# A fused two-block kernel: expert weights made ready earlier, gate exponentials between slabs, rotary partners on VectorE

## The chip, the cores and the metric

The kernel runs on one core of a Trainium2 chip. The metric is device time in microseconds of one execution, as the median of several. Times inside the kernel come from one profiled execution.

## The reference, cut to what matters

Two transformer blocks follow each other on 256 tokens of width 2048. The first has rotary positions on q and k of its first attention; the second ends in a layer that selects 16 of 16384 experts per head and token.

```python
def rope_1d(x, pos):
    ...
    x1, x2 = x[..., :half], x[..., half:]          # half = 16 of 32 features
    return jnp.concatenate([x1 * cos - x2 * sin, x2 * cos + x1 * sin], axis=-1)

def peer_ffn(h, wq, keys, u, v):
    ...
        s = jnp.einsum('thpc,hpnc->thpn', q, keys)
        sv, si = lax.top_k(s, PEER_TOPK)
        ...
        top_s, top_j = lax.top_k(cand, PEER_TOPK)
        eid = jnp.take_along_axis(cid, top_j, axis=-1)
        gate = jax.nn.softmax(top_s.astype(jnp.float32), axis=-1)
        ue = jnp.take(u, eid, axis=0)
        act = jax.nn.gelu(jnp.einsum('thkd,td->thk', ue, xt).astype(jnp.float32), approximate=False)
        ve = jnp.take(v, eid, axis=0)
        return jnp.einsum('thk,thkd->td', (gate * act).astype(xt.dtype), ve)
```

## The kernel before

Every weight matrix is streamed in slabs of 128x1024 f32 (512 KB). SyncE loads them into a ring of four, `raw` (line 132); the load of a slab waits until the slab four places earlier is split. ScalarE rounds each slab in two halves into `w_hi` (`round_slab`, line 147), VectorE takes the rest into `w_lo` (`split_slab`, line 154), both double buffered, and TensorE forms three products per tile from the rounded and the rest parts (`mm3`, lines 163 to 165). A half is rounded when TensorE is through with the same half two slabs before. The semaphores `multiplied`, `hi_ready` and `lo_ready` count halves. All engines run in the order of their code.

The projections of q and k (`opening`). Eight heads' queries are formed, two slabs each. ScalarE copies each result to `staged_q` (line 709), two buffers; six key heads are already in `staged_k` and two more follow. The rotation needs for each feature its partner 16 places away. TensorE makes it by a product with a permutation matrix (`permute`, line 600), in three groups of four and two groups of two, placed between slabs. VectorE then multiplies by cosine, multiplies the permuted part by sine and adds (`rope`, lines 822 to 825). It does one `rope` after each split, and pieces of another sum, line 815, later in the same stage.

The expert layer. The layer is dense: TensorE forms the scores of all 16384 experts, as 128 "experts" of 128 rows, each with two slabs of `u`, slabs m0 to m0 + 255. For the first 34 a score is three products per tile, then ScalarE applies Gelu into `wt` (line 2316). From the 35th on (`wide`) a product of 512 columns, line 2230, takes both parts of h, ScalarE copies the low half out (line 2342), VectorE adds it (`add_low`, line 2511), and ScalarE applies Gelu to that sum one expert later (line 2347). Beside the first 34, VectorE lists the 16 best of each head in ten steps, with the splits between them. After four heads and again after all eight, ScalarE takes the exponentials of the gates (`gate_exp`, line 2321), with a table load before and one after it (line 2322). VectorE finishes places and gates (`finish`). GpSimd then scatters the gates to memory, reads them back in pairs of rows and multiplies them onto `wt` (`weigh`, line 2155).

Then the 256 slabs of `v` follow, slabs v0 to v0 + 255, two for each row of `wt`. That row is rounded into `wj_hi` (line 2286) and split into `wj_lo` (line 2289) by `split_weights`, ahead of the two slabs that it meets. When `u` is done, GpSimd loads `hb` (2 MB) and two parameter rows (1 MB each).

## Time and profile before

| what | value |
|---|---|
| median of 3 runs | 2833.4 us |
| lowest and highest run | 2830.87 and 2835.53 us |
| the profiled execution | 2828.53 us |
| its span, first to last instruction | 2826.8 us |
| its mean granted TensorE clock | 0.992 |
| TensorE busy, share of span | 97% |
| VectorE, ScalarE, GpSimd busy | 61%, 48%, 21% |

Times of single rows are microseconds from the start of the span. In a timeline a row gives start, duration, engine, line and operation; "x4" says that four follow each other closely and the duration is that of all. The bracket gives the idle time before the row and the operation that ended it. The granted clock is a share of full speed: 1.00 is 2.4 GHz and 0.50 is 1.2 GHz.

### The profile page before, as it was taken

To read this page: it belongs to the slowest core of one execution; us is meant where nothing else is said; L and a number is where in the kernel's file an instruction comes from. 1 tells how busy PE (TensorE), PEld (TensorE's weight loads), DVE (VectorE), ACT (ScalarE), POOL (GpSimd) and SP (SyncE) were. 2 spreads that over 40 slices of the span, in tenths; PEclk is the share of its full clock that TensorE was granted. 3 is DMA by queue.
4 is the path that set the end of the run, shared out by engine and by line. 5 is a ranking of instruction groups with operands and counts; after the bars stand their busy time and mean duration, and the time that the engine had idled before them with its cause. 6 is when DMAs were issued, how large, how long until landed. Compare 5 with 4: busy or idle time off the path is not lost.

```text
span 2826.8 us, 49871 instructions
## 1 busy us (share of the span) xinstructions
PE 2742.5 (97%) x15744; PEld 2359.6 (83%) x15744; DVE 1712.2 (61%) x3265; ACT 1348.0 (48%) x2556; POOL 601.6 (21%) x503
## 2 busy tenths in 40 slices
PE   7999999999989999999999999999999999999997
PEld 5798768877779889979999888888888888888886
DVE  4456573335674567768887655555556766666666
ACT  4332463225554454544444555555555555555553
POOL 0001010100000000000004877778712111111110
PEclk9999999999999999999999999999999999999998
DMA  9857534473555555556556777777777666666674
GB/s 383 324 160 258 167 78 138 142 287 99 187 181 182 161 177 166 166 177 194 167 182 172 180 190 187 192 189 190 187 243 235 218 216 219 215 219 215 217 242 142
DMA packets 185444, 554.46 MB, mean 196 GB/s; under 512 B 54064, under 2 KB 54112, under 8 KB 181264
## 3 DMA queue, kind: packets, MB, share of 16 engines
q1 hardware_dynamic: 133776, 485.83, 54.2%
q0 software_dynamic: 51584, 67.53, 9.5%
q8 instruction: 50, 0.82, 0.1%
q14 instruction: 34, 0.28, 0.0%
HBM read 532.17 MB, written 21.10 MB: 196 GB/s over the span
## 4 chain that ended last, share of the span: by engine, by line
PE 52%; DVE 1%; ACT 0%; DMA 0%; issue 0%; ACTq 0%; DVEq 0%; SPq 0%
PE PS L2230 12%; PE PS L163 11%; PE PS L164 11%; PE PS L165 11%; PE PS L2232 6%; DMA raw<-in_v 0%; DVE w_lo L154 0%; PE PS L2201 0%; DVE hb L2569 0%; DVE stats L2544 0%; DVE hb L2541 0%; DVE hb L2567 0%; PE PS L257 0%; ACT w_hi L147 0%; ACT L2322 0%
## 5 line engine op out<-in xcount | busy, mean ns | idle before, releaser
L154 DVE TENSOR_TENSOR w_lo<-raw,w_hi 128x512 fp32r<-128x512 f32 x1666 | 1157.6, 717 | 766.1 <-ACT w_hi L147 759.6
L147 ACT ACTIVATE w_hi<-raw 128x512 fp32r<-128x512 f32 x1666 | 1010.7, 629 | 827.3 <-PE PS L165 766.5
L2230 PE MATMUL PS<-h,w_hi 128*128 128x512 f32 x1504 | 521.6, 394 | 2.0 <-DVE w_lo L154 2.0
L2143 POOL DMA_INDIRECT g_dram<-gt,spot x256 | 416.5, 1627 | 353.6 <-DVE gt L2492 238.8
L2232 PE MATMUL PS<-h,w_lo 128*128 128x256 f32 x1504 | 416.6, 277 | 0.0
L163 PE MATMUL PS<-w_hi,wj_hi 128*128 128x512 f32 x1024 | 399.4, 390 | 3.1 <-DVE wj_lo L2289 3.1
L164 PE MATMUL PS<-w_lo,wj_hi 128*128 128x512 f32 x1024 | 399.1, 390 | 0.0
L165 PE MATMUL PS<-w_hi,wj_lo 128*128 128x512 f32 x1024 | 399.0, 390 | 0.0
L2230 PEld LDWEIGHTS PS<-h,w_hi 128*128 128x128 f32 x1504 | 282.0, 188 | 67.7 <-DVE w_lo L154 2.4
L2232 PEld LDWEIGHTS PS<-h,w_lo 128*128 128x128 f32 x1504 | 282.4, 188 | 0.0
L163 PE MATMUL PS<-h,w_hi 128*128 128x256 f32 x800 | 229.1, 286 | 6.5 <-DVE w_lo L154 2.9
L163 PEld LDWEIGHTS PS<-w_hi,wj_hi 128*128 128x128 f32 x1024 | 192.5, 188 | 44.9 <-DVE wj_lo L2289 2.7
L164 PE MATMUL PS<-h,w_hi 128*128 128x256 f32 x800 | 227.0, 284 | 0.0
L165 PE MATMUL PS<-h,w_lo 128*128 128x256 f32 x800 | 227.0, 284 | 0.0
L165 PEld LDWEIGHTS PS<-w_hi,wj_lo 128*128 128x128 f32 x1024 | 192.7, 188 | 40.1
L164 PEld LDWEIGHTS PS<-w_lo,wj_hi 128*128 128x128 f32 x1024 | 192.7, 188 | 39.6
L2155 POOL TENSOR_TENSOR wt<-wt,pick 128x512 f32 (+1 forms) x64 | 83.0, 1298 | 513.6 <-PE PS L165 481.5
L163 PE MATMUL PS<-h_hi,w_hi 128*128 128x256 f32 x640 | 183.0, 286 | 3.9 <-DVE h_lo L323 2.8
L164 PE MATMUL PS<-h_lo,w_hi 128*128 128x256 f32 x640 | 181.0, 283 | 0.0
L165 PE MATMUL PS<-h_hi,w_lo 128*128 128x256 f32 x640 | 181.0, 283 | 0.0
L163 PE MATMUL PS<-x_hi,w_hi 128*128 128x512 f32 (+1 forms) x512 | 175.4, 343 | 4.0 <-DVE w_lo L154 1.7
L165 PE MATMUL PS<-x_hi,w_lo 128*128 128x512 f32 (+1 forms) x512 | 173.1, 338 | 0.0
(359 smaller groups left out, 4138.5 us busy)
## 6 DMA issues: line engine op xcount, KB each, us to landing
raw<-in_u_s SPq DMA_DIRECT2D x256, 512.0 KB
raw<-in_v SPq DMA_DIRECT2D x256, 512.0 KB
raw<-in_w_in_s SPq DMA_DIRECT2D x112, 512.0 KB
raw<-in_w_in_b SPq DMA_DIRECT2D x64, 512.0 KB
raw<-in_w_out_s SPq DMA_DIRECT2D x64, 512.0 KB
raw<-in_w_in_a SPq DMA_DIRECT2D x52, 512.0 KB
raw<-in_w_mod_s SPq DMA_DIRECT2D x32, 512.0 KB
raw_more<-in_w_mod_s SPq DMA_DIRECT2D x32, 512.0 KB, 8.0
```

The source lines that it names most:

```text
L147: act.activation(w_hi[m % 2][:, half], raw[:, m % NRAW, half], ACT.Copy).then_inc(hi_ready, 1)
L154: dve.tensor_tensor(w_lo[m % 2][:, half], raw[:, m % NRAW, half], w_hi[m % 2][:, half].bitcast(F), ALU.subtract).then_inc(lo_ready, 1)
L163: pe.matmul(out, lhs[0], rhs[0], start=start, stop=False)
L164: pe.matmul(out, lhs[0], rhs[1], start=False, stop=False)
L165: return pe.matmul(out, lhs[1], rhs[0], start=False, stop=stop)
L2143: pool.indirect_dma_start(g_dram, bass.IndirectOffsetOnAxis(spot[:, t, h, k:k + 1], 0), gt[:, t, h, k:k + 1], None, compute_op=ALU.add).th ...
L2155: pool.tensor_tensor(two, two, pick[:, b, :].rearrange("p (j t) -> p j t", j=2), ALU.mult)\
L2230: pe.matmul(PS[:, 6 + j % 2, :], w_hi[m % 2][:, c], h_both[:, kk, :, :].rearrange("p a t -> p (a t)"), start=(kk == 0), stop=False)
L2232: last = pe.matmul(PS[:, 6 + j % 2, 0:T], w_lo[m % 2][:, c], h_hi[:, kk, :], start=False, stop=(kk == KT - 1))
```

## The change

Three edits stand side by side.

The permuting products of TensorE are gone, and with them its waits for `turned`. VectorE makes the partner by a shuffle among 32 partitions, as the first of four instructions of `rope`. `staged_q` has four buffers.

`gate_exp` now stands between the two slabs that are rounded for one expert, and the table load for Gelu behind the second. VectorE's `finish` is parted in two. The second part of its second call comes after the split of the next slab.

At the end of `u`, ScalarE rounds row 0 of `wt` before the Gelu of expert 126 and slab v0 + 1 before that of expert 127; VectorE splits row 0 before the last sum and slab v0 + 1 right behind it. The loops over `v` begin one slab later, in the same sequence as before.

```diff
@@ opening, VectorE
         def rope(x):
             is_key, n = TURNS[x]
-            src = staged_k[:, n % KB, :] if is_key else staged_q[:, n % 2, :]
+            src = staged_k[:, n % KB, :] if is_key else staged_q[:, n % 4, :]
             dst = (k_sb if is_key else q_sb)[:, n, 0:T]
-            dve.wait_ge(permuted, x + 1)
+            dve.wait_ge(k_staged if is_key else q_staged, n + 1)
+            dve.stream_shuffle(roped[:, x % 2, 2, :], src, PARTNER).then_inc(shuffled, 1)
             dve.tensor_tensor(roped[:, x % 2, 0, :], src, cos_t, ALU.mult)
-            dve.tensor_tensor(roped[:, x % 2, 1, :], perm_at(x), sin_t, ALU.mult).then_inc(rotated, 1)
+            dve.wait_ge(shuffled, x + 1)
+            dve.tensor_tensor(roped[:, x % 2, 1, :], roped[:, x % 2, 2, :], sin_t, ALU.mult).then_inc(rotated, 1)
...
@@ opening, TensorE
-                if half == 0 and n >= 2 and n % 2 == 0:
-                    for x in range(2 * n - 4, 2 * n):
-                        permute(x)
...
@@ experts, ScalarE
+        def round_two(r2, j, b=None):
+            round_slab(act, r2, m0 + 2 * j + 1)
+            if b is not None:
+                gate_exp(b)
+            round_slab(act, r2, m0 + 2 * j + 2)
+            if b is not None:
+                act.preload_act_table(ACT.Gelu)
...
-        act.wait_ge(g_ready, 2)
-        wide(None, JW)
+        wide(None, JW, 1)
...
+        if reg is None and j == N_KEYS - 1:
+            round_weights(act, None, 0)
+            gelu(None, N_KEYS - 2)
...
+        wide(None, N_KEYS - 1)
+        round_slab(act, None, v0 + 1)
         gelu(None, N_KEYS - 1)
...
@@ experts, VectorE
-        finish(1)
+        finish_places(1)
...
+        def wide(reg, j):
+            for s in range(2):
+                split_slab(dve, None if reg is None else reg * 2, m0 + 2 * j + s + 1)
+                if reg is None and j == JW and s == 0:
+                    finish_gates(1)
+            if reg is None and j == N_KEYS - 1:
+                rest_weights(dve, None, 0)
+            add_low(reg, j)
```

VectorE in the projections, one rotation of a query: before.

```order
L154 TENSOR_TENSOR w_lo<-raw,w_hi 128x512 [waits hi_ready] x2
L822 TENSOR_TENSOR roped<-staged_q,csta 128x256 [waits permuted]
L823 TENSOR_TENSOR roped<-PS,csta 128x256
L825 TENSOR_TENSOR q_a<-roped 128x256 [waits rotated]
L154 TENSOR_TENSOR w_lo<-raw,w_hi 128x512 [waits hi_ready] x2
```

The same place now.

```order
L154 TENSOR_TENSOR w_lo<-raw,w_hi 128x512 [waits hi_ready] x2
L799 STREAM_SHUFFLE roped<-staged_q 128x256 [waits q_staged]
L800 TENSOR_TENSOR roped<-staged_q,csta 128x256
L802 TENSOR_TENSOR roped<-roped,csta 128x256 [waits shuffled]
L804 TENSOR_TENSOR q_a<-roped 128x256 [waits rotated]
L154 TENSOR_TENSOR w_lo<-raw,w_hi 128x512 [waits hi_ready] x2
```

A fourth instruction has come in, and the wait is for ScalarE's copy and no longer for TensorE.

ScalarE at the second exponential, from the last Gelu out of `PS` to the first low copy: before. Names of semaphores are those of the first stage, which share their numbers: `picks_made` stands for the lists' `sh`, `row_out` for `g_ready`, `scaled` for `acc_free`, `x_split` for `weighed`.

```order
L2316 ACTIVATE wt<-PS 128x256
L35 REGISTER_ALU
L35 COMPARE_AND_BRANCH
L2321 ACT_TABLE_LOAD
L2321 ACTIVATE gt<-gt 128x2x64 [waits picks_made]
L2322 ACT_TABLE_LOAD
L147 ACTIVATE w_hi<-raw 128x512 [waits multiplied,raw_ready1,row_out]
L147 ACTIVATE w_hi<-raw 128x512 [waits multiplied]
L147 ACTIVATE w_hi<-raw 128x512 [waits multiplied,raw_ready2]
L147 ACTIVATE w_hi<-raw 128x512 [waits multiplied]
L2342 ACTIVATE pick<-PS 128x256 [waits scaled,multiplied]
```

The same place now.

```order
L2307 ACTIVATE wt<-PS 128x256
L35 REGISTER_ALU
L35 COMPARE_AND_BRANCH
L147 ACTIVATE w_hi<-raw 128x512 [waits multiplied,raw_ready1]
L147 ACTIVATE w_hi<-raw 128x512 [waits multiplied]
L2293 ACT_TABLE_LOAD
L2293 ACTIVATE gt<-gt 128x2x64 [waits picks_made]
L147 ACTIVATE w_hi<-raw 128x512 [waits multiplied,raw_ready2]
L147 ACTIVATE w_hi<-raw 128x512 [waits multiplied]
L2301 ACT_TABLE_LOAD
L2331 ACTIVATE pick<-PS 128x256 [waits row_out,scaled,multiplied]
```

Two halves are rounded ahead of the exponential, two between it and the second load, and the wait for the gates has moved to the copy. The first exponential stands in the same way.

ScalarE at the end of `u`, now, from expert 127's slabs on (before, `wj_hi` of row 0 came after the last Gelu, then slab v0 + 1).

```order
L147 ACTIVATE w_hi<-raw 128x512 [waits multiplied,raw_ready3]
L147 ACTIVATE w_hi<-raw 128x512 [waits multiplied]
L147 ACTIVATE w_hi<-raw 128x512 [waits multiplied,raw_ready0]
L147 ACTIVATE w_hi<-raw 128x512 [waits multiplied]
L2264 ACTIVATE wj_hi_12212<-wt 128x256 [waits x_split]
L2336 ACTIVATE wt<-pick 128x256 [waits scaled]
L2331 ACTIVATE pick<-PS 128x256 [waits scaled,multiplied]
L147 ACTIVATE w_hi<-raw 128x512 [waits multiplied,raw_ready1]
L147 ACTIVATE w_hi<-raw 128x512 [waits multiplied]
L2336 ACTIVATE wt<-pick 128x256 [waits scaled]
```

The rounding of row 0 stands before two Gelus and a copy that were ahead of it.

## Rows read from the trace of the kernel before

**Rows 1.** The page, first part: busy time of each engine and its share.

```profile
PE 2742.5 (97%) x15744; PEld 2359.6 (83%) x15744; DVE 1712.2 (61%) x3265; ACT 1348.0 (48%) x2556; POOL 601.6 (21%) x503
```

**Rows 2.** Waits of TensorE: releaser, us in total, times, longest.

```profile
PE PS L163 <- DVE wj_lo L2289: 3.1, 2, 2.4
```

**Rows 3.** Timeline of ScalarE in the projections: copies of three queries.

```profile
155.79 0.39 ACT L709 ACTIVATE staged_q<-PS 128x256 f32<-128x256 f32 x1 [3.86 <-PE PS L165]
...
161.48 0.38 ACT L709 ACTIVATE staged_q<-PS 128x256 f32<-128x256 f32 x1 [2.21 <-DVE k_a L825]
...
168.89 0.39 ACT L709 ACTIVATE staged_q<-PS 128x256 f32<-128x256 f32 x1 [3.94 <-PE PS L165]
```

**Rows 4.** Timeline of VectorE: split, first operation of a rotation, next split.

```profile
156.72 1.29 DVE L154 TENSOR_TENSOR w_lo<-raw,w_hi 128x512 fp32r<-128x512 f32 x2 [1.52 <-ACT w_hi L147]
157.93 0.42 DVE L822 TENSOR_TENSOR roped<-staged_k,csta 128x256 f32<-128x256 f32 x1
158.27 0.42 DVE L823 TENSOR_TENSOR roped<-PS,csta 128x256 f32<-128x256 f32 x1
...
159.06 1.29 DVE L154 TENSOR_TENSOR w_lo<-raw,w_hi 128x512 fp32r<-128x512 f32 x2
```

**Rows 5.** Groups of VectorE's instructions: mean ns; and ns min/median/max.

```profile
L2049 DVE MATCH_VALUE_LOAD i<-t,eq 128x8 f32 x48 | 3.9, 82 | 3.9 <-DVE t L2047 0.5
...
L779 DVE TENSOR_SCALAR xT<-xT,ab,mk x32: 396/411/1709, 31.2 to 130.7; 128x256 f32<-128x256 f32 x32
```

**Rows 6.** ScalarE's timeline, first exponential; a window (PEclk is the granted clock).

```profile
1480.90 0.38 ACT L2316 ACTIVATE wt<-PS 128x256 f32 x1 [2.35 <-PE PS L165]
...
1486.66 0.38 ACT L2316 ACTIVATE wt<-PS 128x256 f32 x1 [2.35 <-PE PS L165]
1487.07 1.28 ACT L2321 ACT_TABLE_LOAD   x1
1488.36 0.31 ACT L2321 ACTIVATE gt<-gt 128x128 f32<-128x128 f32 x1
...
1496.16 0.38 ACT L2316 ACTIVATE wt<-PS 128x256 f32 x1 [3.98 <-PE PS L165]
...
1492.00:1495.00 3.00, 3.00 (x16) 3.00 (x16) 3.00 (x12) 0.17 (x1) 0.00 (x0) 0.51 0.60 168
```

**Rows 7.** Timeline of ScalarE across the second exponential.

```profile
1582.56 0.39 ACT L2316 ACTIVATE wt<-PS 128x256 f32 x1 [2.35 <-PE PS L165]
...
1590.37 0.39 ACT L2342 ACTIVATE pick<-PS 128x256 f32<-128x256 f32 x1 [2.30 <-PE PS L2232]
...
1595.92 0.39 ACT L2342 ACTIVATE pick<-PS 128x256 f32<-128x256 f32 x1 [2.14 <-PE PS L2232]
```

**Rows 8.** From `u` to `v`: TensorE's timeline, a window, VectorE's timeline.

```profile
2108.57 0.50 PE L163 MATMUL PS<-w_hi,wj_hi 128*128 128x512 f32 x1 [2.40 <-DVE wj_lo L2289]
...
2110.00:2112.00 2.00, 2.00 (x7) 1.52 (x6) 1.25 (x3) 0.63 (x1) 1.64 (x2) 0.50 0.94 389
...
2127.51 0.49 PE L163 MATMUL PS<-w_hi,wj_hi 128*128 128x512 f32 x1 [0.71 <-DVE wj_lo L2289]
...
2131.85 0.42 DVE L2289 TENSOR_TENSOR wj_lo<-wt,wj_hi 128x256 fp32r<-128x256 f32 x1
...
2137.28 0.42 DVE L2289 TENSOR_TENSOR wj_lo<-wt,wj_hi 128x256 fp32r<-128x256 f32 x1
```

**Rows 9.** GpSimd, ScalarE; queues 2110:2114, then 2114:2124: packets, MB, share.

```profile
2062.04 1.30 POOL L2155 TENSOR_TENSOR wt<-wt,pick 128x512 f32<-128x512 f32 x1 [11.46 <-PE PS L2232]
...
2106.48 0.54 POOL L2172 DMA_DIRECT2D hb<-h_dram  x1 [31.20 <-PE PS L2232]
...
2123.98 1.15 ACT L147 ACTIVATE w_hi<-raw 128x512 fp32r<-128x512 f32 x2 [1.96 <-DMA raw<-in_v]
...
q0 software_dynamic: 116, 1.65, 97.6%
...
q0 software_dynamic: 421, 2.47, 59.9%
q1 hardware_dynamic: 419, 1.56, 39.4%
```

More of the change, by code:

```diff
@@ L588, in _ @@
                             keys(k)
-                        def permute(x):
-                            is_key, n = TURNS[x]
-                            before = max([y for y in range(x) if PERM_BANK[y] == PERM_BANK[x]], default=None)
-                            if before is None:
-                                pe.wait_ge(k_staged, PERM_BANK[x] + 1)
-                            else:
-                                pe.wait_ge(turned, before + 1)
-                            pe.wait_ge(k_staged if is_key else q_staged, n + 1)
-                            src = staged_k[:, n % KB, :] if is_key else staged_q[:, n % 2, :]
-                            pe.matmul(perm_at(x), perm, src, start=True, stop=True).then_inc(permuted, 1)
                         for n in range(HEADS):
@@ L694, in key_copy @@
                                 act.wait_ge(key_done, n + 1)
+                            else:
+                                act.wait_ge(turned, turn_of(1, n - KB) + 1)
                             act.activation(k_sb[:, n, T:2 * T], PS[:, at, T:2 * T], ACT.Copy)
@@ L2309, in _ @@
                             query(j, 2 + u)
-                    def experts(reg, j):
-                        r2 = None if reg is None else reg * 2
-                        for s in range(2):
-                            round_slab(act, r2, m0 + 2 * j + s + 1)
-                        wait_multiplied(act, r2, m0 + 2 * j + 2)
-                        act.activation(wt[:, j if reg is None else reg + j, :], PS[:, 6 + j % 2, 0:T], ACT.Gelu).then_inc(acc_free, 1)
                     def gate_exp(b):
@@ new lines, in _, with next_slabs @@
+                    wide(None, JW)
+                    wide(None, JW + 1)
+                    with loop(dve, N_KEYS - JW - 4, 2) as j:
+                        for u in range(2):
+                            wide(j, JW + 2 + u)
+                    for j in range(N_KEYS - 2, N_KEYS):
+                        wide(None, j)
+                    split_slab(dve, None, v0 + 1)
+                    def next_slabs(j, u, last=False):
+                        split_slab(dve, None if j is None else j * 2, v0 + 2 * u + 2)
+                        pieces = j is None and H_AT <= u < H_AT + 8
+                        if pieces:
+                            finish_piece(dve, hb, 2 * (u - H_AT), par, (late_in, 48), h_made)
+                        rest_weights(dve, j, u + 1)
+                        if not last:
+                            split_slab(dve, None if j is None else j * 2, v0 + 2 * u + 3)
+                        if pieces:
+                            finish_piece(dve, hb, 2 * (u - H_AT) + 1, par, (late_in, 48), h_made)
@@ new lines, in _ @@
+                    with loop(dve, H_AT, 2) as j:
+                        for u in range(2):
+                            next_slabs(j, u)
+                    for u in range(H_AT, H_AT + 8):
+                        next_slabs(None, u)
+                    with loop(dve, N_KEYS - 4 - H_AT - 8, 2) as j:
+                        for u in range(H_AT + 8, H_AT + 10):
+                            next_slabs(j, u)
+                    next_slabs(None, N_KEYS - 4)
+                    next_slabs(None, N_KEYS - 3, True)
```

120 lines of the change are left out of this document (52 added, 68 removed).

## The prediction

> **What bounds the kernel now.** I read the busy shares of the page first: TensorE is busy 97% of the span, no other engine over 61% [rows 1]. So only two things can shorten the kernel: less work on TensorE, or fewer moments in which it stands still or runs at its lower clock. Then I read who TensorE waits for. The wait that bears the name of an operation of this change is `wj_lo`, 3.1 us in two pieces [rows 2]. The other idle moments have the helper's line 154 as their releaser, so only the timelines tell which they are. I looked at four stretches: the projections of q and k near 130 to 220 us, both exponentials near 1487 and 1583 us, and the passage from `u` to `v` near 2106 us. What a stretch costs I take from a regular mark (one ScalarE copy per product) against its undisturbed period, since that counts idle time and lower clock together.
>
> **Rotary partners.** The copies of `staged_q` lie 5.69 us apart where no permuting product stands between them, and 7.41 us where four do [rows 3]. Four cost 1.72 us. There are three groups of four and two groups of two, so TensorE loses 3 x 1.72 + 2 x 0.86 = 6.9 us of work that the change removes. It is all on the bounding engine.
>
> What is added is 16 shuffles on VectorE, of 128x256 f32 each. The trace shows no shuffle. Bounds: below, the smallest load of an operand on VectorE, 0.08 us; above, the slowest operation of this size, 1.71 us, in a group whose median is 0.41 [rows 5]. I take the ordinary 128x256 operation, 0.34 us from start to start [rows 4], plus 0.08 us for a mask load, 0.42 us, since a shuffle of that size reads and writes what such an operation does. The table of the Trainium skill, VectorE: DVE Perf Modes, "The perf-mode tier table", puts the shuffle at one element a cycle in f32, like tensor_tensor; for 2048 elements it states 2400 ns beside 2293 ns, which for this size would give, as an estimate, 0.44 us instead of 0.42, and the same sum.
>
> Is VectorE fast enough? Per slab it has the split of two halves, 1.21 us, and one rotation, 1.13 us [rows 4]. With the shuffle that is 2.76 us. TensorE will need 5.69 / 2 = 2.85 us per slab. So VectorE is at 97% for twelve slabs, and the limit for a shuffle is 2.85 - 2.34 = 0.51 us. The order helps: a split comes first and its rotation behind it. A first half is ready after some 1.7 us of the 2.85, so one long rotation is still covered. ScalarE's waits for `turned` go to queries four back, done long before. The waits of TensorE for `turned` become waits for copies that are older than the product in front. Inside the bounds the answer changes: with a shuffle of 1.71 us VectorE lacks 1.2 us on each of twelve slabs, 14.4 less 1.2 of cover, and the part loses 6.3 us. The row it is nearest to is the median, so I count 6.9 us, with -6.3 and 6.9 as its ends. The gate pieces, queued behind the rotations on VectorE, are all taken with sixteen slabs of this stage still to come, so TensorE ends it in either case.
>
> **First exponential.** Before it `wt` is written every 5.76 us (1480.90, 1486.66), across it 9.50 us [rows 6]: 3.74 us lost. The row of the windows shows why this is more than the idle time: the granted clock behind it is 0.51, the lower level. ScalarE did two table loads of 1.28 us and an exponential of 0.31 us while nothing was rounded ahead. Now the first slab is rounded before. With G the start of the last Gelu, the rounding of slab 37 ends at G + 1.4, the exponential at G + 3.0, slab 38's first half is rounded at G + 3.6 and split at G + 4.3. TensorE wants it at G + 5.5. The second half is rounded at G + 4.2, the table is back at G + 5.5, and the next Gelu is due at G + 5.76. Everything fits, with 1.2 us left on the path to TensorE and 0.3 on the Gelu. Gain 3.7 us, lower bound 2.2 if a list operation of VectorE falls in front of the split.
>
> A rule of the Trainium skill speaks against this: ScalarE: Activation LUTs, "What ACT_TABLE_LOAD costs", adds a drain of some 1.38 us to each load, 2.66 us in all. By it two loads and the exponential would take 5.6 us of a period of 5.76, and I would count about 1.5 us less at each of the two places. The trace disagrees: the exponential starts 0.01 us after a load of 1.28 us [rows 6], so the sum keeps 1.28.
>
> **Second exponential.** 1582.56 to 1590.37 is 7.81 us where 5.55 is regular (1590.37 to 1595.92) [rows 7]: 2.26 us lost, without a lower clock. Here VectorE also had to finish the gates before anything else. Now slab 69 is split first, the gates (1.0 us) follow the exponential at G + 3.05, and slab 70 is split at G + 4.7 where TensorE wants it at G + 5.25. Half a microsecond is left, so it is the narrower of the two. Gain 2.3 us, lower bound 1.3. GpSimd's scattering starts later for the last four heads only, and it is then still busy with the first four.
>
> **From `u` to `v`.** The first product of `v` starts at 2108.57 after 2.40 us of idle time, and then the clock is 0.50 [rows 8]. Slab 6 of `v` (the first is slab 0), three experts on, starts at 2127.51. One expert takes 5.43 us (2131.85 to 2137.28), so undisturbed it would start at 2106.2 + 16.3 = 2122.5. 5.0 us are lost: 2.4 idle, 0.7 in the stop that the last row names, and the other 1.9 by the clock. The change makes expert 0's weights before the last Gelus. `wj_hi` can run at 2104.1 and `wj_lo` at 2104.8, and slab 1 is split by 2108.4, wanted at 2108.7. GpSimd weighed the first pair at 2062 [rows 9], so ScalarE's wait for it, now in front of two Gelus, has 40 us to spare. This removes the first 4.3 us.
>
> But it does not give 4.3. The second stop is a transfer. GpSimd asks for 4 MB (`hb` and two parameter rows) as soon as `u` is done, at 2106.48 in both kernels. From 2110 to 2114 its queue has the engines alone (1.65 MB), from 2114 to 2124 the two queues move 421 and 419 packets, 2.47 and 1.56 MB [rows 9]. They alternate, so the slabs get 0.156 MB/us where TensorE eats 0.52 MB in 2.72 us, 0.19. In the kernel before, the slow start hid part of this. In the new one slabs 5 and 6 are asked for 2 and 4 us earlier, and get perhaps 0.3 MB between 2111 and 2114.6; slab 6 then lands near 2122.3 instead of 2123.98. From landing to the product it took 3.5 us before, with VectorE slowed beside GpSimd's weighing; I take 3. So slab 6's products start at 2125.3, after a stop of 2.8 us in place of 0.7: gain 2.2 us of 5.0. Bounds: 0 (slab 6 lands no earlier) and 5.0 (it lands in time).
>
> The rule of the Trainium skill on this, DMA: Bandwidth & Descriptors, "Queues, rings and completion order", is that each engine takes turns between its queues packet by packet. The trace agrees with 421 packets against 419.
>
> **Sum.** 6.9 + 3.7 + 2.3 + 2.2 = 15.1 us. The profiled execution took 2828.5 us (span 2826.8), so it would be 2813.4. That execution is 4.9 us under the median of the runs, 2833.4; the forecast for a median is 2833.4 - 15.1 = 2818.3 us.
>
> **Rivals.**
> Transfer takes all back: 4 MB and the slabs share a full set of engines whatever TensorE does. For it: the engines have no free time from 2110 to 2124. Against: slabs moved nothing for 4 us. Gain 12.9, time 2820.5.
> Transfer costs nothing: slab 6 lands by 2120. Gain 17.9, time 2815.5.
> VectorE binds at the rotations: from a shuffle of 0.51 us on. At twice the ordinary one, 0.84, it lacks 0.33 us on twelve slabs, 4.0 less 1.2 of cover; gain 12.3, time 2821.
> Slower: TensorE, kept idle a third of each slab by a shuffle of 1.71 us, falls to its lower clock there. At 0.51 it started 16 such products in 3.00 us [rows 6], 0.19 us each, so a slab of 24 takes 4.5 us instead of 2.85: twelve slabs lose 19.8 against the 15.1 gained, time 2838. It decides where idle moments of the shuffle's time less 0.51 us, once per slab, bring the clock down; the stop at the first exponential did so, the one at the second did not. Only one contended row speaks for such a length.
> The table loads drain: ScalarE would hold the next slab's rounding back by 1.5 us at both exponentials; gain 12.1, time 2821. That row above speaks against it.
> The change does not do what it says, since another wait stands behind each stop: gain under 5 us. For it only that releasers are inferred.
>
> **How the numbers follow.** Forecast as above 0.60; transfer takes all 0.15; transfer costs nothing 0.08; VectorE binds 0.07; drain 0.03; not what it says 0.04; slower 0.03. Of these, all but the last two save well over 0.2% (5.7 us, about what a measurement of this kernel can tell from no change): 0.93, which I lower to 0.90 since the runs before already differ by 4.7 us among themselves. Same 0.06, slower 0.04. The range goes from no giveback with a run's scatter, 2812, to VectorE binding together with a full giveback, 2827.
>
> **What would show it.** No product of line 600's kind; `staged_q` every 5.7 us; a shuffle row near 0.42 us. `wt` every 5.76 us and the low copy every 5.55 us across the exponentials. TensorE without idle time at the start of `v` and at full clock, then one stop of some 3 us at slab 6 with `raw` as releaser of ScalarE. Wrong would be: VectorE `w_lo` as TensorE's releaser near 150 to 190 us, or a stop longer than 5 us near 2120.

## The result, and the profile after

| | kernel before | changed kernel |
|---|---|---|
| median of 22 runs | 2841.45 us | 2830.57 us |
| lowest and highest | 2830.87 and 2847.48 | 2824.62 and 2834.64 |
| profiled execution, its span | 2828.5, 2826.8 | 2828.4, 2826.7 |
| granted clock, mean of the span | 0.992 | 0.990 |

The ratio is 0.9969, with a 95% interval from 0.9960 to 0.9978: 0.3% faster. (It is not the quotient of the two medians, which is 0.9962, a gain of 10.9 us.) The forecast was 2818.3 us with a range of 2812 to 2827, so the time lies 12.3 us above the forecast and 3.6 us above the range. (One execution of the changed kernel took 5477 us. It counts in the median of 22, is left out of the second row and of the ratio, and nothing here explains it.) The 22 times of the kernel before fall into two groups: nine from 2830.87 to 2835.53, median 2833.7, and thirteen from 2838.40 to 2847.48, median 2843.4. The three times on which the forecast was built all belong to the lower group. This turns out to be half of the story.

The page's first part for the changed kernel, answering [rows 1], and its wait of TensorE that answers [rows 2] (releaser, us in total, times, longest):

```profile
PE 2750.3 (97%) x15712; PEld 2360.3 (84%) x15712; DVE 1717.2 (61%) x3297; ACT 1352.2 (48%) x2556; POOL 600.8 (21%) x503
```

```profile
PE PS L163 <- DVE wj_lo L2269: 2.4, 3, 1.0
```

TensorE has 32 products fewer, and yet is busy 7.8 us longer. To find where, I took the start of every 20th rounding of a weight slab by ScalarE in both traces and followed the difference, after less before. It moves only here:

| stretch | after less before, us | what moves it |
|---|---|---|
| opening, 30 to 46 us | +3.15 | the lower clock |
| rotary partners, 145 to 225 us | -6.85 | the edit |
| 280 to 844 us | +1.35 | longer drops of the clock at ends of stages |
| first exponential | -3.76 | the edit |
| second exponential | -2.26 | the edit |
| wide experts, first to last copy of the low half | +9.92 | see below |
| `u` to `v`, and the end | -1.68 | the edit |
| sum | -0.13 | |

The four edits gave 14.55 us, where the sum said 15.1. The rest was given back, 9.9 us of it in a stretch that no line of the change touches.

**The rotary partners** in ScalarE's and VectorE's timelines of the changed kernel, against [rows 3, 4]:

```profile
157.23 0.39 ACT L686 ACTIVATE staged_q<-PS 128x256 f32<-128x256 f32 x1 [2.13 <-PE PS L165]
162.92 0.39 ACT L686 ACTIVATE staged_q<-PS 128x256 f32<-128x256 f32 x1 [2.21 <-PE PS L165]
```

```profile
158.17 1.29 DVE L154 TENSOR_TENSOR w_lo<-raw,w_hi 128x512 fp32r<-128x512 f32 x2 [0.26 <-ACT w_hi L147]
159.38 0.01 DVE L799 LOAD_MASK_SELECT roped<-staged_k  x1
159.38 0.45 DVE L799 STREAM_SHUFFLE roped<-staged_k 128x256 f32<-128x256 f32 x1
159.72 0.41 DVE L800 TENSOR_TENSOR roped<-staged_k,csta 128x256 f32<-128x256 f32 x1
...
160.84 1.28 DVE L154 TENSOR_TENSOR w_lo<-raw,w_hi 128x512 fp32r<-128x512 f32 x2
```

Every copy of a query now stands 5.69 us behind the one before. The shuffle has a duration of 0.44 us, but the next operation starts 0.34 us after it, like any other of this size; the mask load that I had added, 0.08 us, takes 0.01. The estimate from the Trainium skill, VectorE: DVE Perf Modes, "The perf-mode tier table", was 0.44 us. The duration in the trace, 0.44 beside 0.41 for the product with the cosine, agrees; but I had put it in as the time from start to start, and that is 0.34.

**The exponentials**, in ScalarE's timeline, against [rows 6, 7]:

```profile
1484.29 0.38 ACT L2307 ACTIVATE wt<-PS 128x256 f32 x1 [2.35 <-PE PS L165]
1485.74 1.28 ACT L2293 ACT_TABLE_LOAD   x1
1487.03 0.31 ACT L2293 ACTIVATE gt<-gt 128x128 f32<-128x128 f32 x1
1489.95 0.38 ACT L2307 ACTIVATE wt<-PS 128x256 f32<-128x256 f32 x1 [0.27 <-PE PS L165]
...
1576.45 0.39 ACT L2307 ACTIVATE wt<-PS 128x256 f32 x1 [2.35 <-PE PS L165]
...
1582.00 0.39 ACT L2331 ACTIVATE pick<-PS 128x256 f32<-128x256 f32 x1
1587.67 0.38 ACT L2331 ACTIVATE pick<-PS 128x256 f32<-128x256 f32 x1 [2.20 <-PE PS L2211]
```

Across the first, 5.66 us in place of 9.50; across the second, 5.55 in place of 7.81. ScalarE still had 0.27 us idle before the Gelu at 1489.95, as the forecast's 0.3 said. But the last two rows already show what went wrong: 5.67 us from one low copy to the next, where [rows 7] has 5.55.

**The wide experts.** The groups of TensorE's products from 1700 to 1900 us, first of the kernel before, then of the changed one:

```profile
L2230 PE MATMUL PS<-h,w_hi 128*128 128x512 f32 x578 | 200.4, 394 | 0.0
L2232 PE MATMUL PS<-h,w_lo 128*128 128x256 f32 x578 | 160.1, 277 | 0.0
```

```profile
L2209 PE MATMUL PS<-h,w_hi 128*128 128x512 f32 x567 | 200.4, 399 | 0.0
L2211 PE MATMUL PS<-h,w_lo 128*128 128x256 f32 x566 | 159.0, 281 | 0.0
```

The same products, no idle time, the full clock in both, and 578 against 567 in the same 200 us. Over the 94 wide experts the copies come every 5.547 us before and every 5.653 after, evenly from the third to the last; with 16 pairs of products for a copy that is 347 ns a pair against 353. I call these the quick and the slow pace. TensorE's timeline of the kernel before has both. Here are eight starts of its 512-column products ahead of the stop at the second exponential (the first and the last shown), the stop, and eight from the stretch behind it:

```profile
1582.26 0.40 PE L2230 MATMUL PS<-h,w_hi 128*128 128x512 f32 x1
...
1584.73 0.40 PE L2230 MATMUL PS<-h,w_hi 128*128 128x512 f32 x1
...
1587.29 0.50 PE L2230 MATMUL PS<-h,w_hi 128*128 128x512 f32 x1 [2.04 <-DVE w_lo L154]
...
1599.88 0.39 PE L2230 MATMUL PS<-h,w_hi 128*128 128x512 f32 x1
...
1602.30 0.40 PE L2230 MATMUL PS<-h,w_hi 128*128 128x512 f32 x1
```

Seven pairs take 2.47 us before the stop and 2.42 after it. The distances between these starts are 349, 350 and 361 ns in turn before the stop, as in the whole stretch of the changed kernel, and 343 and 350 in turn behind it. The kernel before began the wide experts at the slow pace, stood still for 2.04 us, and went on at the quick one. The change took that stop away. The products ahead of the stop are the first pass of TensorE's loop, and its later passes run the same instructions at the quick pace, so the pace does not belong to a place in the code.

**From `u` to `v`**, TensorE's timeline (the first product of `v` and the three stops), ScalarE's, and the queues from 2114 to 2124 us (packets, MB, share), against [rows 8, 9]:

```profile
2107.56 0.40 PE L163 MATMUL PS<-w_hi,wj_hi 128*128 128x512 f32 x1
...
2114.08 0.50 PE L163 MATMUL PS<-w_hi,wj_hi 128*128 128x512 f32 x1 [0.85 <-DVE wj_lo L2269]
2126.30 0.49 PE L163 MATMUL PS<-w_hi,wj_hi 128*128 128x512 f32 x1 [1.02 <-DVE wj_lo L2269]
2132.82 0.49 PE L163 MATMUL PS<-w_hi,wj_hi 128*128 128x512 f32 x1 [0.55 <-DVE wj_lo L2269]
```

```profile
2123.88 1.16 ACT L147 ACTIVATE w_hi<-raw 128x512 fp32r<-128x512 f32 x2 [2.60 <-DMA raw<-in_v]
```

```profile
q0 software_dynamic: 355, 2.71, 64.4%
q1 hardware_dynamic: 355, 1.32, 33.7%
```

`v` starts without idle time and at the full clock. It starts at 2107.56, where the forecast, on the time axis of the kernel before, had 2106.2, so what can be compared is the distance: slab 6 starts 18.7 us after the first product, 0.4 us sooner than the forecast 19.1 (2125.3 less 2106.2). The rows say 355 packets against 355, so the queues take turns, as the forecast had it.

### The profile page after: what moved, and what is told of

Read it like the earlier page. It is cut to its first block, busy times and chain, and to the rows that moved or that the text cites. A ratio compares the mean times of both kernels' runs of the same rounds, so it can differ in the third digit from the quotient of the medians.

```text
span 2826.7 us, 49812 instructions
## 1 busy us (share of the span) xinstructions
PE 2750.3 (97%) x15712; PEld 2360.3 (84%) x15712; DVE 1717.2 (61%) x3297; ACT 1352.2 (48%) x2556; POOL 600.8 (21%) x503
## 4 chain that ended last, share of the span: by engine, by line
PE 53%; DVE 1%; DMA 0%; ACT 0%; issue 0%; DVEq 0%; ACTq 0%; SPq 0%
PE PS L2209 12%; PE PS L163 11%; PE PS L164 11%; PE PS L165 11%; PE PS L2211 6%; DMA raw<-in_v 0%; PE PS L2180 0%; DVE hb L2583 0%; DVE w_lo L154 0%; DVE stats L2558 0%; DVE hb L2555 0%; DVE hb L2581 0%; PE PS L257 0%; DVE wj_lo L2269 0%; ACT w_hi L147 0%
## 5 line engine op out<-in xcount | busy, mean ns | idle before, releaser
L2209 PE MATMUL PS<-h,w_hi 128*128 128x512 f32 x1504 | 531.5, 399 | 0.0
L164 PE MATMUL PS<-x_lo,w_hi 128*128 128x512 f32 (+1 forms) x512 | 174.1, 340 | 0.0
```

The lines of the kernel that those rows point to most:

```text
L164: pe.matmul(out, lhs[0], rhs[1], start=False, stop=False)
L2209: pe.matmul(PS[:, 6 + j % 2, :], w_hi[m % 2][:, c], h_both[:, kk, :, :].rearrange("p a t -> p (a t)"), start=(kk == 0), stop=False)
```

## The experiments

Unless said otherwise each is an edit of the changed kernel. "Pace" is the mean distance of two low copies of the wide experts in the profiled execution. The runs were made on four chips, each beside its own runs of the kernel before, whose medians go from 2835.3 to 2839.3 us; compare the ratios of different rows and not their medians.

| run | median, us (runs) | ratio to before, 95% interval | pace, us |
|---|---|---|---|
| changed kernel again | 2828.0 (12) | 0.9978 [0.9967, 0.9989] | 5.653 |
| second exponential undone | 2824.95 (12) | 0.9964 [0.9951, 0.9978] | 5.547 |
| one stop, expert 36 | 2824.14 (6) | 0.9954 [0.9939, 0.9969] | 5.654 behind it |
| five stops | 2831.23 (12) | 0.9979 [0.9967, 0.9991] | both |
| rotary edit alone | 2832.37 (10) | 0.9983 [0.9965, 1.0000] | 5.653 |
| all but the rotary edit | 2836.94 (10) | 0.9996 [0.9980, 1.0012] | 5.653 |
| seam edit alone | 2833.62 (10) | 0.9996 [0.9979, 1.0013] | 5.547 |
| loads apart | 2825.84 (12) | 0.9963 [0.9947, 0.9979] | 5.653 |
| order 512, 256, 256, 512 | 2824.0 (4) | 0.9957 [0.9940, 0.9974] | 5.573 |
| that order, loads apart | 2821.0 (6) | 0.9928 [0.9908, 0.9948] | 5.573 |
| order 512, 512, 256, 256, loads apart | 2819.3 (6) | 0.9946 [0.9926, 0.9965] | 5.573 |

**The second exponential undone.**

```diff
-                    wide(None, JW, 1)
+                    gate_exp(1)
+                    act.preload_act_table(ACT.Gelu)
+                    act.wait_ge(g_ready, 2)
+                    wide(None, JW)
```

On VectorE `finish_gates(1)` goes back behind `finish_places(1)`.

> The changed kernel with one edit undone: the gates' second exponential, and the normalisation behind it, stand again ahead of the wide experts, so that TensorE stops there for some 2.0 us. Theory A (the wide experts' pace is set by what TensorE did before: after the stop the 512- and 256-column products follow each other in .347 us a pair, without it in .354): the stop comes back (+2.3) and the copies of the low half go from one per 5.65 us to one per 5.55 us, 94 times 0.10 = -9.8; time 7 to 8 us below the changed kernel's, some 2823. Theory B (the pace comes from where the changed code or its buffers lie, or differs from run to run whatever the kernel): the copies stay at 5.65 us and the stop is only paid, +2.3, some 2833.

TensorE's stop is back, and behind it the pace is 5.547. TensorE's timeline, then ScalarE's low copies:

```profile
1585.65 0.50 PE L2209 MATMUL PS<-h,w_hi 128*128 128x512 f32 x1 [2.04 <-DVE w_lo L154]
```

```profile
1594.28 0.39 ACT L2334 ACTIVATE pick<-PS 128x256 f32<-128x256 f32 x1 [2.14 <-PE PS L2211]
...
1599.90 0.39 ACT L2334 ACTIVATE pick<-PS 128x256 f32<-128x256 f32 x1 [2.22 <-PE PS L2211]
...
1605.37 0.39 ACT L2334 ACTIVATE pick<-PS 128x256 f32<-128x256 f32 x1 [2.14 <-PE PS L2211]
```

The copies from first to last take 515.84 us, to the hundredth what they take in the kernel before. The profiled execution took 2824.1 us, 4.2 under that of the changed kernel, with 8.7 us more at the lower clock. This run takes the slow pace away by putting back one stop. But its twelve times spread from 2821.3 to 2836.0: seven up to 2825.8, five from 2828.8 on. Its ratio, 0.9964, is not told apart from the changed kernel's 0.9969 and 0.9978 either, as the intervals overlap. So the trace shows the change of pace, and the times alone do not confirm the 7 to 8 us that I expected. A second look at the cause was needed.

**One short stop ahead of expert 36.** The loop of TensorE over the wide experts is cut in two, with a wait between.

```diff
+                    with loop(pe, 2, 2) as j:
+                        for u in range(2):
+                            experts_wide(j, JW + u)
+                    pe.wait_ge(low_out, 2)
```

> The changed kernel with one short stop added: ahead of expert 36, the third wide one, TensorE waits until ScalarE has copied expert 35's low half, some 0.8 us. Theory A (a stop lets TensorE take up the quicker pace): 91 of the 92 wide experts after it run at 5.55 instead of 5.65 us, -9 us, for a stop of 0.8: some 2822. Theory A2 (only a stop as long as the 2.0 us of the kernel before does it): nothing but the stop, +0.8, some 2831. Theory B (placement, or the run): +0.8 too, but then the five stops of the other kernel change no pace either.

The profile shows the stop and no change of pace: 5.654. By the profile alone this would have refuted the idea. But the profiled execution took 2831.07 us and the other five 2820.65 to 2826.47.

> The changed kernel with the one stop ahead of expert 36, once more. Its profile ran at 5.65 us a copy, and five of its six times lay some 8 us below what that profile gave. If one kernel with a stop gives either pace by chance, this profile shows 5.55 (five in six) and a time of some 2822. If the profile shows 5.65 again, recording may itself decide, as the two profiles of the kernel before, both 5.55, would allow.

The second profile is at 5.654 as well, 2830.49 us. Two profiled executions of this kernel lie at 2830.5 to 2831.1, five others below 2826.5. Whether recording favours one pace here, or chance did it, these seven can't tell.

**Five stops, and twelve.** The same edit at five places (experts 50 and 82 as above; 66, 98 and 112 with `pe.wait_ge(acc_free, e + 2)`, a longer one), and at twelve.

> The changed kernel with five stops of TensorE among the wide experts: ahead of experts 50 and 82 until the low half of the expert before is copied (some 0.8 us), ahead of 66, 98 and 112 until its sum is made as well (some 1.3 us). Theory A: the copies go from one per 5.65 us to one per 5.55 us behind the first stop that is long enough, seen within one trace: if at 50, -7.8 us and 5 stops, +5.5, some -2; if the pace changes only behind 66, -6.2 + 5.5. If stops set the pace anew each time, it may also fall back behind one of them. Theory B: 5.65 us throughout, and +5.5 us, some 2836.

ScalarE's low copies around the stop ahead of expert 66, from the run with five:

```profile
1755.94 0.38 ACT L2341 ACTIVATE pick<-PS 128x256 f32<-128x256 f32 x1 [2.22 <-PE PS L2211]
1761.41 0.38 ACT L2341 ACTIVATE pick<-PS 128x256 f32<-128x256 f32 x1 [2.14 <-PE PS L2211]
1768.73 0.38 ACT L2341 ACTIVATE pick<-PS 128x256 f32<-128x256 f32 x1 [2.27 <-PE PS L2211]
1774.32 0.38 ACT L2341 ACTIVATE pick<-PS 128x256 f32<-128x256 f32 x1 [2.20 <-PE PS L2211]
1780.05 0.38 ACT L2341 ACTIVATE pick<-PS 128x256 f32<-128x256 f32 x1 [2.27 <-PE PS L2211]
```

The copies alternate, 5.47 and 5.63 at the quick pace, 5.59 and 5.73 at the slow one. Here a stop turns quick into slow. In order, the five stops gave quick, slow, quick, quick, quick. One trace, one program, the same lines of source, and the pace changes in both directions, at stops only. It stays as it is between them. The edit cuts TensorE's loop into six, each with instructions of its own, so this trace alone could not exclude that their place in the program decides; the kernel before, with both paces in one loop, speaks against that.

> The changed kernel with twelve like stops of TensorE, some 0.9 us each, ahead of experts 38, 46, ... 126. Theory A (each stop draws the pace anew by chance): stretches of 5.55 and of 5.65 us in no order, two of three at 5.55 by the five stops seen so far (four of five) and the one at 36 (5.65). Theory A3 (a stop of this length and place in the loop gives always the same): all stretches alike, or in turn. Time: stops 12 times 0.9 = +10.8, less 8 us if most stretches run at 5.55.

Of the first eleven stops one (expert 46) gave the quick pace, ten the slow; the twelfth stands too near the end to tell. So a stop is needed for a change and doesn't assure it. My "two of three" from the first kernels was wrong as a rate, and stops of one length gave either pace, so the length alone isn't what decides.

**The rotary edit alone, and all but it.** The first is the kernel before with the edits in the projections, the second the other edits.

> The kernel before with the rotary edit alone. From the predicted term, -6.9 us: TensorE's 64 products of partners gone, VectorE with room; in the trace of the whole change 5.1 between the first and the last copy of q and 1.7 behind them. Whether the clock's drop at 31 to 41 us, which all five kernels with the whole change show and the kernel before does not (+3.1), comes with this edit: if yes the net is -3.8, if it comes from elsewhere -6.9. The wide experts, whose stop is there, run at 5.55 or 5.65 us a copy as in the kernel before.

> The kernel before with all of the change but the rotary edit, so without a stop of TensorE ahead of the wide experts. Theory A (without a stop the wide experts always keep the pace of 5.65 us): one group of times, none 10 us below the others, and a profile with 5.65; the time is the changed kernel's + 6.9, some 2835, level with the middle of the kernel before. Theory B (the pace is a chance of the run): two groups again, at some 2825 and 2835. The opening: with the rotary edit alone no drop of the clock came at 31 us, with the whole change in each profile; if these other edits bring it, it is here too.

Without the rotary edit the first to the last copy of a query takes 45.02 us, with it 39.88, and from there on the run without it lies 7.2 to 7.6 us behind the changed kernel up to the last stage. The term was 6.9, of 32 products of TensorE (not 64, as the expectation has it). With the rotary edit alone the stop is in the program. TensorE's waits from 1570 to 1600 us:

```profile
PE PS L2209 <- DVE w_lo L154: 2.0, 1, 2.0
```

It is the same stop for the same reason as in the kernel before, and this time the slow pace followed, 5.653. ScalarE's low copies behind it:

```profile
1592.78 0.38 ACT L2321 ACTIVATE pick<-PS 128x256 f32<-128x256 f32 x1 [2.20 <-PE PS L2211]
...
1598.50 0.38 ACT L2321 ACTIVATE pick<-PS 128x256 f32<-128x256 f32 x1 [2.27 <-PE PS L2211]
...
1604.08 0.38 ACT L2321 ACTIVATE pick<-PS 128x256 f32<-128x256 f32 x1 [2.18 <-PE PS L2211]
```

That is the clearest pair: one stop, 2.04 us in both, either pace behind it. Its ten times also split, five at 2824.2 to 2830.6 and five at 2834.1 to 2840.1. The ten of the run without the rotary edit, which has no stop there, lie within 6.1 us, from 2835.2 to 2841.3. A spread by itself proves little, though: the changed kernel (in its two sets of runs) and the one with the loads apart have no stop there either, and theirs are 10.0, 11.7 and 13.4 us wide. In those the time goes with the granted clock (loads apart: 2821.1 us at 0.993, 2834.5 at 0.988), so only runs at one clock can be compared, as below.

**The changed kernel again.**

> The changed kernel, unchanged, on the same chip as the three beside it. Theory A (chance at each stop of TensorE, no stop here): the wide copies come every 5.65 us again, whatever the run, and the time is near 2829. Theory B (a chance in each run): 5.65 in some runs, 5.55 in others; the profile may show either, and the times fall in two groups 10 us apart, as they do for the kernel before.

5.653 us and 525.76 from first to last copy, as in its first profile. Five profiles of kernels with no stop ahead of or within the wide experts (this one twice, all but the rotary edit, loads apart, the shuffle made twice) show the slow pace each time. The twelve times of this run of the changed kernel go from 2823.7 to 2835.4 us, ten of them up to 2830.9 and two at 2835.2 and 2835.4; those two were granted 0.988 and 0.989, the ten 0.989 to 0.992. Fourteen executions of the changed kernel in the two sets were granted 0.990, and they lie from 2828.4 to 2834.1 without two groups.

**The kernel before again.**

> The kernel before, unchanged, looked at once more. Its 22 times fall in two groups, 9 from 2830.9 to 2835.5 us and 13 from 2838.4 to 2847.5. Theory A with chance in it: in the lower group the wide experts ran at 5.55 us a copy (as in the profile shown), in the upper at 5.65 us, so that a profile of 2843 us shows 5.65. Theory C (the groups come from the clock's drops at the stages' ends): 5.55 us in either, and the granted clock differs in some stretch outside the wide experts by 9 us' worth.

2828.47 us, and 515.84 us from first to last copy again. The profile fell in the lower group, so it can't exclude theory C for the upper group. The times can. On the four chips 22 executions of the kernel before were granted 0.990, and they form two groups: twelve from 2829.9 to 2834.6 us and ten from 2840.8 to 2845.8. (A step of 0.001 in the clock is 2.8 us of a span of 2827, less than the gap.) The rotary edit alone is alike: four below and three above were granted 0.989 to 0.990 and lie 8.6 us or more apart. So the clock does not make the groups. That the pace makes them is the likely reading, since their distance has its size, but it is not shown: no profile fell in the upper group, and each of the three programs that were profiled twice showed one pace both times (the kernel before the quick one, the changed kernel and the one with the stop at 36 the slow one).

**The clock in the opening.** Three windows from 30 to 45 us (columns: PE, weight loads, VectorE, ScalarE, GpSimd, granted clock, DMA share, GB/s): the changed kernel, then the one with the stop at 36 in its second profile, then the last kernel of the table.

```profile
30.00:45.00 15.00, 13.26 (x86) 7.61 (x86) 6.10 (x16) 3.48 (x8) 0.00 (x0) 0.66 1.03 411
```

```profile
30.00:45.00 15.00, 13.49 (x101) 8.04 (x102) 7.18 (x20) 4.38 (x10) 0.00 (x0) 0.89 1.02 410
```

```profile
30.00:45.00 15.00, 12.35 (x102) 8.01 (x103) 7.15 (x21) 4.43 (x10) 0.00 (x0) 1.00 1.02 409
```

The kernel with the stop had 0.66 here in its first profile and 0.89 in its second, from the same program: the lower clock lasted 10.2 us and then 3.4. The last kernel, with all edits of the change in it, had no drop. So the length of the drop varies from one execution to the next. That the change has no part in it is not shown. Of the fifteen profiles of kernels that hold the edit from `u` to `v`, fourteen have a drop here, 3.4 to 10.2 us long; the three of kernels without it (the kernel before twice, the rotary edit alone) have none. That edit stands some 2000 us later, and what could link the two stays open.

**The seam alone**, the kernel before with the edit from `u` to `v`.

> The kernel before with the edit from u to v alone: the second operands of v's first slabs rounded ahead. By the predicted term -2.2 us, by the trace of the whole change -1.4 to -1.7 from the last wide copy on; the stop ahead of the wide experts is in it, so two groups of times as before. If this edit brings the clock's drop at 31 us, +3 at the opening as well; if not, one of the two exponentials' edits does, or it is chance.

Against the kernel before its roundings are 5.97 us late at 2030 us and 4.10 late at 2200, so the seam gains 1.87 us, against the term's 2.2 and the 1.7 seen in the whole change. The stops in its trace are 0.90, 1.35 and 0.30. A gain of this size is far below what two groups of times can resolve, and the ratio says no difference. Its clock dropped in the opening, for 3.4 us, and once more right behind the stop ahead of the wide experts, which ran at the quick pace afterwards.

**Loads apart.** The three transfers at the seam no longer follow each other at once.

```diff
-                    for i, name in enumerate(("ln1_g", "ln1_b")):
-                        pool.dma_start(par[i][:, :], bcast(io[name])).then_inc(late_in, 16)
-                    with loop(pool, N_KEYS - 4 * GB, 2 * GB) as j:
+                    for n in range(2 * GB, 8 * GB, 2):
+                        weigh(None, n)
+                        pool.wait_ge(weighed, n + 2)
+                        fetch(None, n + 2 * GB)
+                        if n in (10, 14):
+                            i = (n - 10) // 4
+                            pool.dma_start(par[i][:, :], bcast(io[("ln1_g", "ln1_b")[i]])).then_inc(late_in, 16)
+                    with loop(pool, N_KEYS - 10 * GB, 2 * GB) as j:
```

> The changed kernel with the three transfers at the seam from u to v apart: the 2 MB of the carried h stay at the first slab of v, ln1's gain goes out four slabs, ln1's bias twelve slabs later, each 1 MB. If they are what holds up ScalarE at v's slabs 6 and 8 (TensorE's stops of 1.02 and 0.55 us at 2126.3 and 2132.8), these stops go and the time falls by up to 1.6 us; their share of the queues spread over 70 us in place of 20. If the carried h alone does it, the first stop stays and the gain is 0 to 0.6. If the stops come from GpSimd's weighing at the seam, nothing changes.

TensorE's timeline from 2100 to 2150 us, and the queues from 2114 to 2124:

```profile
2113.72 0.50 PE L163 MATMUL PS<-w_hi,wj_hi 128*128 128x512 f32 x1 [0.17 <-DVE wj_lo L2274]
```

```profile
q1 hardware_dynamic: 600, 2.20, 57.7%
q0 software_dynamic: 285, 1.30, 36.5%
```

One stop of 0.17 us is left of 2.42. The slabs' queue moved 2.20 MB where it had 1.32. By the roundings, 2.6 us more of the seam are gained, more than the 1.6 I expected, since the stop of 0.85 at 2114.1 goes too. In time it is 2825.84 against 2828.0 on the same chip, which the overlapping intervals do not tell apart; the gain is read from the traces. The transfer was what held up slab 6, as the forecast said.

**Another order of the products.** Every second block has its 256-column product first; the sums are the same, added in another order.

```diff
+                                for hi in ((1, 0) if k % 2 == 0 else (0, 1)):
```

> The changed kernel with the wide experts' products in another order: of each two blocks of features the 512- and 256-column products stand 512, 256, 256, 512 in place of 512, 256, 512, 256. If the two paces are two settled patterns of loads and products of that sequence, this has one of its own: should each exchange of a 256-column product's weights be what costs the 27 to 34 ns a pair over its 768 columns at 2.4 GHz (320 ns), two 256-column products in a row leave a load of 188 ns behind one of 107 ns twice, and the pace is slower, 5.8 us or more a copy, +14 us. If the pattern is broken and the loads keep up, 5.55 or less, -10 us or more. If the order has no part in it: 5.65.

> The order 512, 256, 256, 512 with the five stops of stops5. If that order has one pace, all six stretches run at 5.574 us a copy, whatever the stops, and the stops cost the 5.7 us they cost there. If it has two paces as well, stretches between stops differ, and the 5.574 seen so far is one of them.

5.573 us a copy, and with the five stops every stretch keeps it. The low copies around the stop ahead of expert 82:

```profile
1850.63 0.38 ACT L2345 ACTIVATE pick<-PS 128x256 f32<-128x256 f32 x1 [2.16 <-PE PS L2211]
...
1857.31 0.38 ACT L2345 ACTIVATE pick<-PS 128x256 f32<-128x256 f32 x1 [2.23 <-PE PS L2211]
...
1862.80 0.39 ACT L2345 ACTIVATE pick<-PS 128x256 f32<-128x256 f32 x1 [2.15 <-PE PS L2211]
...
1868.45 0.38 ACT L2345 ACTIVATE pick<-PS 128x256 f32<-128x256 f32 x1 [2.23 <-PE PS L2211]
```

6.68 across the stop, 5.49 and 5.65 behind it. This order showed one pace in all eight stretches of its three profiles, and it is within 0.03 us of the quick one without needing a stop.

> Two edits that each gained, together: the wide experts' products in the order 512, 256, 256, 512 (5.574 us a copy in place of 5.653, 94 times, -7.4) and the three transfers at the seam apart (-2.4 between slab 0 of v and slab 12 in their trace). From the changed kernel's 2828.0: 2818 to 2819, and one group of times.

> As turned_apart, but with the wide experts' products in twos: 512, 512, 256, 256. If what counts is how often a 256-column product stands ahead of a 512-column one (once in two blocks there, as in turned_apart), the pace is 5.57 again and the time 2821. If each order has its own pattern of loads, it differs: 5.5 to 5.7, 2814 to 2832. The time tells which order is the one to keep.

```diff
+                            for k, hi in [(q + s, hi) for q in range(0, 8, 2) for hi in (1, 0) for s in range(2)]:
```

Both orders take 518.32 us from the first to the last low copy, 7.44 less than the changed kernel. With the loads apart they are the fastest kernels of this study: 2821.0 us at 0.9928 [0.9908, 0.9948], and 2819.3 at 0.9946 [0.9926, 0.9965], measured beside different runs of the kernel before. The intervals overlap, so neither order is shown to be the better one. The first of them lies clear of the changed kernel's 0.9960 to 0.9978, the second does not quite.

**Each shuffle twice.** `dve.stream_shuffle` is called a second time into a spare buffer that nobody reads.

> The changed kernel with each of the 16 shuffles made twice, the second copy unused, which measures the limit of 0.51 us that the prediction set for a shuffle: VectorE has 0.26 us idle a slab, 0.52 for the two turns of a head, and two more shuffles ask 0.66 (by start to start, 0.33 each) to 0.88 us (by duration, 0.44). If that limit holds, the copies of q go from one per 5.70 us to 5.84 to 6.06, +1.0 to 2.5 us over seven of them, and somewhat more at the four turns behind; TensorE then shows stops for VectorE there. If the idle time can't be used, +0.88 each, +6.2 over seven. If nothing moves, VectorE had more room than the rows say.

VectorE's splits between 140 and 215 us (count, busy us and mean ns, idle time before), first of the changed kernel's second profile, then of this one:

```profile
L154 DVE TENSOR_TENSOR w_lo<-raw,w_hi 128x512 fp32r<-128x512 f32 x44 | 28.8, 688 | 24.5 <-ACT w_hi L147 24.5
```

```profile
L154 DVE TENSOR_TENSOR w_lo<-raw,w_hi 128x512 fp32r<-128x512 f32 x44 | 28.7, 686 | 21.0 <-ACT w_hi L147 20.9
```

First to last copy went from 39.87 to 40.75 us, +0.88, just under the 1.0 to 2.5 expected. The first four distances stay at 5.69 us and the last three are 5.89, 6.04 and 6.05, so the room ahead was used up first, and then each head lost 0.35 us. Behind the four turns the roundings are 1.5 us later than in the changed kernel's second profile, 0.3 of it from before this stage. Neither trace shows an idle time of TensorE there, so the loss is spread over its products; how, the rows do not tell. So two shuffles a slab, 0.66 us from start to start, do cost, and one of 0.34 doesn't.

## Why the prediction was wrong, point by point

**The rotary partners**: right. 6.85 us in the trace, 7.2 in the run that lacks the edit, against 6.9. The shuffle took the middle value, and VectorE kept 0.26 us idle at every second split. That 32 products went and nothing waited for VectorE is the mechanism as forecast.

**The first exponential**: right, 3.76 for 3.7. The exponential again starts 0.01 us after a load of 1.28, so nothing of a drain shows.

**The second exponential**: its own term was right, 2.26 for 2.3. **Here stands the step that failed**: "5.55 is regular (1590.37 to 1595.92)". I took the period of the undisturbed stretch behind the stop as a property of the work. It was one of two paces, and the stop that I removed stood between them. In the sum the wide experts stood at nothing, for no other reason than this. The check that I named, "the low copy every 5.55 us across the exponentials", holds across the exponential itself and fails from the next copy on, at 5.67. The kernel before's own trace had the evidence, seven pairs in 2.47 us ahead of the stop. No rival had it, and my range had no room for it: 93 distances at 0.107 us are 9.9 us.

**From `u` to `v`**: the mechanism was right, with a term of 2.2 that measured 1.7. Slab 6 came 18.7 us behind the first product for 19.1, but not after one stop of 2.8 us: its own was 1.02, one that I hadn't named, at slab 2, had taken 0.85 before it, and another at slab 8 took 0.55 after it. Spacing the transfers takes all three away but 0.17 us, which confirms what held them up.

**The sum and the scale.** 15.1 forecast for the edits, 14.55 seen. Against the profiled execution the forecast was 2813.4 and the time 2828.4, a miss of 15.0: 9.9 for the pace, 4.5 for the clock (3.15 and 1.35), 0.55 for the edits. Against the medians the picture is another one. The reference of 2833.4 came from three runs of the lower group. The group above it lies 9.7 us higher, which is what the slow pace costs. Seen from that group, 2843.4, the changed kernel gains 12.9 us; seen from the lower one, 3.2. The change traded a program that often has the quick pace and pays for its stops for one without: the five profiles of kernels that lack the stop never showed it. That the upper group of the kernel before is the slow pace is argued from the matching size, and from the groups that stay when executions at one clock are compared; no profile fell in it.

**The rivals.** "VectorE binds", "the loads drain" and "slower" did not occur. "The change does not do what it says" has the gain of the profiled execution (0.1 us), but not for its reason, since no other wait stood behind the removed ones. My chance of 0.90 for faster by over 0.2% went with what came, at 0.31%, with 0.22% at the near end of the interval. That was in part luck: it needs the upper group of the kernel before, of which I knew nothing, and against the lower group, on which I had built, the gain is 3.2 us, 0.1%.

## What to carry to other kernels

An undisturbed period is a measurement of a state, not a property of the instructions: before counting on it, compare it on both sides of the stop that a change removes. Where a loop of products of two widths is steady and bound by TensorE, its order is worth a try by itself; here an order that showed one pace behind every stop recovered 7.4 of the 9.9 us. And look at the single times of the reference before building on their median: three that agree can all come from one of two groups.

## What the runs showed of the hardware that I had not expected

- A steady stream of 512- and 256-column products at the full clock ran at 347 or at 353 ns a pair, with loads, data and idle time alike. The starts of the 512-column products show the pattern: at the slow pace every third distance is some 361 ns between ones of 348 to 351, at the quick pace none is above 351. The pace held for as long as nothing stopped TensorE, up to 94 experts, and it changed only at stops, in either direction, with stops from 0.76 to 2.04 us. It is there from the first pairs on. Of the fifteen stops of 0.76 to 0.80 us that the experiments put in and that leave a stretch to read, three were followed by the quick pace, and the first distance behind each of these is 460 ns; behind the twelve others it is 446 to 450. Behind longer stops it doesn't tell the two apart. What in a stop decides stays open; so does whether recording an execution shifts the odds.
- A shuffle of 128x256 f32 within groups of 32 partitions costs VectorE no more than an ordinary operation: 0.44 us, the next one 0.34 us after it, with 0.01 to 0.02 us for its mask.
- The clock's drop in the opening had two lengths in two profiles of one program, 10.2 and 3.4 us (a mean of 0.66 and 0.89 over the same 15 us), so part of a difference between two profiles can be this and not what an edit does.
